# Linear attention's output projection in token halves, and the mixers' lead product one step earlier

**Profile.** The page is one execution under the profiler, slowest core; times in us unless marked ns, Lnnn a source line. Parts: engine busy times, 40 slices in busy tenths (PEclk is TensorE's granted clock), DMA queues, the critical chain, the costliest instruction groups (busy, mean ns, idle before and its releaser), DMA issues.

```text
span 2309.7 us, 28550 instructions
## 1 busy us (share of the span) xinstructions
PE 2269.6 (98%) x11640; PEld 1921.3 (83%) x11640; DVE 1077.2 (47%) x1439; ACT 888.3 (38%) x1426; POOL 274.0 (12%) x276
## 2 busy tenths in 40 slices
PE   7999999999999999999999999998999999999998
PEld 7887799988988779998788898887888888888887
DVE  4323399954433259983624252326344344342343
ACT  5122477744322257773434142323222222222232
POOL 0097200000029600000013020000000000000000
PEclk9999999999999999999999999999999999999999
DMA  6111000033311000003411101322111111124232
GB/s 202 37 55 37 1 1 1 1 137 111 92 55 55 18 1 1 1 8 121 146 60 37 64 19 37 111 73 85 53 54 47 43 54 43 47 95 150 92 127 73
DMA packets 104210, 141.48 MB, mean 61 GB/s; under 512 B 11670, under 2 KB 65094, under 8 KB 104102
## 3 DMA queue, kind: packets, MB, share of 16 engines
q1 hardware_dynamic: 104102, 139.97, 18.3%
HBM read 123.18 MB, written 16.78 MB: 61 GB/s over the span
## 4 chain that ended last, share of the span: by engine, by line
PE 94%; DVE 3%; ACT 1%; issue 1%; DMA 0%; SPq 0%; DVEq 0%; ACTq 0%
PE ps L199 24%; PE ps L201 24%; PE ps L200 24%; PE ps L970 5%; PE ps L985 3%; PE ps L986 3%; PE ps L957 2%; PE ps L958 2%; PE ps L934 1%; PE ps L228 1%; PE ps L275 1%; PE ps L921 1%; PE ps L1949 1%; PE ps L671 1%; DVE hT_lo L290 1%
## 5 line engine op out<-in xcount | busy, mean ns | idle before, releaser
L199 PE MATMUL ps<-w_hi,hT_hi 128*128 128x512 f32 (+1 forms) x1760 | 678.9, 386 | 1.8 <-DVE hT_lo L238 1.4
L201 PE MATMUL ps<-w_hi,hT_lo 128*128 128x512 f32 (+1 forms) x1760 | 672.7, 382 | 0.0
L200 PE MATMUL ps<-w_lo,hT_hi 128*128 128x512 f32 (+1 forms) x1760 | 672.3, 382 | 0.0
L183 DVE TENSOR_TENSOR w_lo<-w_raw,w_hi 128x2048 fp32r<-128x2048 f32 x89 | 207.7, 2334 | 542.1 <-ACT w_hi L167 539.6
L199 PEld LDWEIGHTS ps<-w_hi,hT_hi 128*128 128x128 f32 x1760 | 332.0, 189 | 65.7 <-DVE hT_lo L238 1.9
L201 PEld LDWEIGHTS ps<-w_hi,hT_lo 128*128 128x128 f32 x1760 | 331.9, 189 | 64.3
L200 PEld LDWEIGHTS ps<-w_lo,hT_hi 128*128 128x128 f32 x1760 | 332.0, 189 | 62.6 <-issue 0.5
L199 PE MATMUL ps<-hT_hi,w_hi 128*128 128x512 f32 x832 | 324.2, 390 | 5.0 <-DVE X L2519 2.7
L167 ACT ACTIVATE w_hi<-w_raw 128x2048 fp32r<-128x2048 f32 x71 | 135.9, 1914 | 502.2 <-PE ps L201 502.2
L201 PE MATMUL ps<-hT_hi,w_lo 128*128 128x512 f32 x832 | 323.7, 389 | 0.0
L200 PE MATMUL ps<-hT_lo,w_hi 128*128 128x512 f32 x832 | 323.7, 389 | 0.0
(11 more groups left out here) (203 smaller groups left out, 2365.0 us busy)
## 6 DMA issues: line engine op xcount, KB each, us to landing
w_raw<-in_ffn_w_up SPq DMA_DIRECT2D x44, 512.0 KB, 4.8
w_raw<-in_ffn_w_down SPq DMA_DIRECT2D x22, 1024.0 KB, 4.9
w_raw<-in_w_in SPq DMA_DIRECT2D x21, 1024.0 KB, 5.1
x_mid<-X SPq DMA_DIRECT2D x24, 512.0 KB, 2.7
w_raw<-in_gla_w_in SPq DMA_DIRECT2D x12, 1024.0 KB, 5.2
X<-in_x SPq DMA_DIRECT2D x16, 512.0 KB, 6.9
w_raw<-in_w_out SPq DMA_DIRECT2D x8, 1024.0 KB, 7.0
X<-x_mid SPq DMA_DIRECT2D x16, 512.0 KB, 7.2
```

What stands on the lines that cost most here:

```text
L183: engine.tensor_tensor(self.p.w_lo[:, slot, 0:size], self.p.w_raw[:, slot, 0:size], plane(self.p.w_hi[:, slot, 0:size]), ALU.subtract).the ...
L199: nc.tensor.matmul(out, a_hi, b_hi, start=first, stop=False)
L200: nc.tensor.matmul(out, a_hi, b_lo, start=False, stop=False)
L201: return nc.tensor.matmul(out, a_lo, b_hi, start=False, stop=last)
```

**Old kernel.**

| | before |
|---|---|
| median of 3 runs | 2314.97 us |
| the profiled execution | 2311.51 us |
| its span | 2309.7 us |
| TensorE busy | 2269.6 us (98%) |
| weight loads | 1921.3 us (83%) |
| VectorE busy | 1077.2 us (47%) |
| ScalarE busy | 888.3 us (38%) |
| chain that ended last | PE 94%, DVE 3%, ACT 1%, issue 1% |

**Task.**

```python
def first_block(x, ...):
    for l in range(2):
        h = rmsnorm(x, pre_g[l])
        proj = h @ w_in[l]                      # 2,816 columns
        ...                                     # gMLP half y_a, attention half y_b
        out = concatenate([y_a, y_b]) @ w_out[l]
        x = x + rmsnorm(out, post_g[l])
    return x

def second_block(x, ...):
    x = x + gla_mixer(rms_norm(x, norm1), ...)  # ends: (o * silu(r)) @ w_out
    x = x + conv_ffn(rms_norm(x, norm2), ...)   # begins: u = h @ w_up
    return rms_norm(x, final_norm)
```

**Patch.** In both mixers LEAD goes from 6 to 5: the lead product of tile t follows output tile t + 5 and the transposes of tile t + 1. In linear attention's output the second column group is computed by halves of the tokens: tiles 0 to 3 through both halves of the depth, then tiles 4 to 7 through the first half of the depth and through the second. The transposes follow two steps behind (TURN = 2) in a loop whose first four steps are the first-half products of tiles 4 to 7. The first feed-forward parts then wait for their own banks alone, and the transposes of the last two tiles stand behind one part each. ScalarE and VectorE work on the transposes four steps behind the tiles, and split the first feed-forward weight piece at step 4 (before, step 2).

```diff
@@ -434,6 +434,15 @@
 
         engine.wait_ge(self.lo_ready, 2)
 
+
+def pe_late_half(prog, pe, w, t, half_done):
+
+    if t < TT // 2:
+        mm = pe_wide_tile(prog, 0, TT // 2 + t, TT // 2 + t, w.slot(2))
+        if t == TT // 2 - 1:
+            mm.then_inc(half_done, 1)
+        return None
+    return pe_wide_tile(prog, 1, t, t, w.slot(3))
 
 MIXER_ORDER = [COL_Q, COL_VA, COL_U, COL_GA, COL_GB]
 MIXER_PIECES = 1 + 2 * len(MIXER_ORDER)
@@ -1323,7 +1332,7 @@
     att = Attention(prog, inp)
     sems = prog.take_phase()
     ov = x_dst.rearrange("(t p) d -> p t d", p=P)
-    TURN, LEAD = 4, 6
+    TURN, LEAD = 4, 5
 
     @block.sync
     def _(sp):
@@ -1615,7 +1624,7 @@
                 if t == 4:
                     w.ready(pe, U0 + 1)
                 v_tile(0, 1, t - 4, V_TILES[t - 4])
-        for t in (2, 3):
+        for t in (3,):
             v_tile(0, 1, t, V_TILES[t])
         for t in range(4, TT):
             pe.wait_ge(nxt.lo_done, max(2 * t + 2, 2 * TT - 4 + V_TILES[t] + 1))
@@ -2253,7 +2262,7 @@
     xv = x_src.rearrange("(t p) d -> p t d", p=P)
     ov = x_dst.rearrange("(t p) d -> p t d", p=P)
     SMALL = 2 * 16
-    TURN = 3
+    TURN = 2
 
     def banks(j, part):
 
@@ -2327,23 +2336,29 @@
         for t in range(TT):
             pe_wide_tile(prog, 1, t, t, w.slot(1)).then_inc(o_acc_ready, 1)
         w.ready(pe, 2)
-        for t in range(TT):
+        for t in range(TT // 2):
             pe.wait_ge(o_acc_free, t + 1)
-            mm = pe_wide_tile(prog, 0, t, t, w.slot(2))
-        mm.then_inc(o_half_done, 1)
+            pe_wide_tile(prog, 0, t, t, w.slot(2))
         w.ready(pe, 3)
+        for t in range(TT // 2):
+            pe_wide_tile(prog, 1, t, t, w.slot(3)).then_inc(o_acc_ready, 1)
         nxt.bank_free = lambda pe, b: pe.wait_ge(o_acc_free, TT + b + 1)
         for i in range(TT):
-            pe_wide_tile(prog, 1, i, i, w.slot(3)).then_inc(o_acc_ready, 1)
+            if i < TT // 2:
+                pe.wait_ge(o_acc_free, TT // 2 + i + 1)
+            mm = pe_late_half(prog, pe, w, i, o_half_done)
+            if mm is not None:
+                mm.then_inc(o_acc_ready, 1)
             at_tile(nxt.turn, pe, i - TURN)
         w.ready(pe, U0)
         pe.wait_ge(nxt.lo_done, TT)
+        pe.wait_ge(o_acc_free, TT + TT // 2 + 1)
+        unit_part(0, w.slot(U0), 0, 4)
+        nxt.turn(pe, TT - 2)
+        pe.wait_ge(o_acc_free, TT + TT // 2 + 3)
+        unit_part(0, w.slot(U0), 2, 4)
+        nxt.turn(pe, TT - 1)
         pe.wait_ge(o_acc_free, 2 * TT)
-        unit_part(0, w.slot(U0), 0, 4)
-        nxt.turn(pe, TT - 3)
-        unit_part(0, w.slot(U0), 2, 4)
-        nxt.turn(pe, TT - 2)
-        nxt.turn(pe, TT - 1)
         pe.wait_ge(nxt.lo_done, 2 * TT)
         unit_part(0, w.slot(U0), 1, 4)
         unit_part(0, w.slot(U0), 3, 4)
@@ -2429,7 +2444,10 @@
         for t in range(TT):
             square(0, t)
         w.split_hi(act, 3)
-        for i in range(TT + TURN):
+        for i in range(TT + TT // 2):
+            at_tile(nxt.hi, act, i - TT // 2)
+            if i == TT // 2:
+                w.split_hi(act, U0)
             if i < TT:
                 square(1, i)
                 if i == 0:
@@ -2437,9 +2455,6 @@
                 act.wait_ge(squared, TT + i + 1)
                 nc.scalar.activation(stat[:, 3, i:i + 1], stat[:, 1, i:i + 1], ACT.Sqrt,
                                      bias=stat[:, 2, i:i + 1], scale=1.0 / D).then_inc(rooted, 1)
-            if i == 2:
-                w.split_hi(act, U0)
-            at_tile(nxt.hi, act, i - TURN)
         w.split_hi(act, U0 + 1)
         act.wait_ge(cw_turned, 1)
         nc.scalar.activation(CW[:].rearrange("p j f -> p (j f)"), prog.ps[:, 0, 0:8 * FT],
@@ -2537,13 +2552,13 @@
         nc.vector.tensor_scalar(stat[:, 2, :], stat[:, 0, :], 1.0 / D, EPS, ALU.mult, ALU.add
                                 ).then_inc(based, 1)
         w.split_lo(dve, 3)
-        for i in range(TT + TURN):
+        for i in range(TT + TT // 2):
+            at_tile(nxt.lo, dve, i - TT // 2)
+            if i == TT // 2:
+                w.split_lo(dve, U0)
             if i < TT:
                 take(1, i)
-            if i == 2:
-                w.split_lo(dve, U0)
             at_tile(scale, dve, i - 1)
-            at_tile(nxt.lo, dve, i - TURN)
         w.split_lo(dve, U0 + 1)
         dve.wait_ge(cw_taken, 1)
```

**Predicted.** TensorE, busy for 98% of the span, was taken to set the end. From 2315 us, 6.6 for first waits and 2.7 for later mixer waits, less 4.2 in linear attention's output, gave 2320 us, range 2315.5 to 2325.

**After the run.** The kernel needs nearly the same time, 0.43% more.

The changed kernel takes 2324.4 us (median of 6 runs, 2323.6 to 2326.8) against 2314.5 us before (6 runs): a ratio of 1.0043, 95% interval 1.0033 to 1.0053. That is 9.9 us slower, where the terms of the forecast came to 5.1 us. The profiled execution took 2326.0 us.

What follows compares the result with a forecast made beforehand.

Steps and rivals of the forecast that it cites:

- the terms of the forecast: Whole kernel: 6.6 us for first waits and 2.7 us for later mixer waits, less 4.2 us in linear attention's output.
- the forecast's opening one: TensorE, busy 98% of the span: matrix products stay the same, only waits move, and these go straight to the time.
- The mixers were to lose 9.3 us (6.6 and 2.7): Both mixers: 6.6 us more waiting before the first lead products, plus 2.7 us as tile 7 comes later against VectorE's chain.
- linear attention's output was to gain 4.2 us: Linear attention's output: of three waits on VectorE, 2.7 and 1.2 us vanish, about 1.5 of 1.9 stays; about 4.2 us less.
- 3.3 us at each boundary for the first wait: Both mixer boundaries: first lead product waits about 5.2 us for tile 0's low halves instead of 1.90, 3.3 us more each.
- 0.9 us in the first mixer: First mixer, behind the first wait: tile 7 comes later against VectorE's chain, 0.9 us estimated from VectorE's step lengths.
- 1.8 us in the second mixer: Second mixer, behind the first wait: tile 7 comes later against VectorE's chain, 1.8 us estimated from VectorE's step lengths.
- left the clock to the range: Second mixer: a longer gap may again cost a stretch at lower granted clock (0.81 before); no size in the sum.

**Why the forecast had the direction and not the size.**

The main cause of the 9.9 us: with the lead product (the next layer's first product on a token tile) one step earlier, TensorE reaches it before VectorE has written the input that it multiplies, stands idle, and afterwards works for some microseconds at half its clock. In the first boundary the first lead product waits 5.22 us, in the second 5.21 us, where 1.90 us were waited before. With the step put back to six in both mixers and the rest of the change kept, the kernel took 2307.4 us, 0.32% under before; with the step alone changed it took 2331.5 us, 0.73% over before.

The step that failed is the forecast's opening one, that the products stay the same and only waits move: the products became slower behind the longer waits. Two terms of the sum were too small besides, one on each side, and the errors went against each other. The mixers were to lose 9.3 us (6.6 and 2.7) and lost 16.7 us, linear attention's output was to gain 4.2 us and gained 7.3 us. That the result fell inside the range, 0.6 us below its upper end, is in part luck: with a gain of 4.2 us in linear attention's output it would have been about 2327 us.

Point by point:

- The forecast gave 3.3 us at each boundary for the first wait, from the place of the low halves in VectorE's program. That held: 5.2 less 1.9 us, twice.
- It added 0.9 us in the first mixer because output tile 7 would come later against VectorE's chain. Measured: a wait of 1.06 us, on the low half of tile 3, which VectorE writes behind its work on output tile 7.
- It added 1.8 us in the second mixer, by estimates of VectorE's steps. Here the term was mis-sized: the wait on tile 3's low half is 1.16 us, and the one on the second lead weight piece 3.77 us where it had been 0.31 us, 4.6 us more together. VectorE's split of that piece was left in its program behind the low halves of tile 5, a place that served a lead product six steps behind. With the split moved ahead of them the wait was 0.84 us and the kernel took 2320.6 us in place of 2324.4.
- It left the clock to the range, as something that might cost a stretch in the second mixer, and put nothing for it into the sum. This was the larger miss. The granted clock read 0.50 in windows behind both 5.2 us waits and 0.59 behind the weight piece, and TensorE was busy 6.2 us longer in all for the same products. With 17 products of no use put into each 5.2 us wait, of which they fill 4.1 us, and the lead product no earlier, the clock read 1.00 behind them and the kernel took 2321.4 us, 3.0 us less. The Trainium skill, "TensorE: Matmul & The Clock Gate", section "What's actually happening", says that the clock is set by how busy the engine has been of late. This pair of runs agrees, 1.00 against 0.50 with nothing changed but the engine's being busy.
- Linear attention's output was to give back 4.2 us. Its three waits of 2.7, 1.9 and 1.2 us became 1.7 and 0.2 us, 3.9 us less, and the stage is 4.4 us shorter than in the first trace of before, 6.0 us shorter than in the second, in which the clock had fallen behind the 2.7 us wait. Timed alone, this half gained 7.3 us. The term was right by the trace that it was taken from, and too small in part because that trace was of an execution that lost no clock there: the stage takes 415.6, 417.1 and 417.1 us in the three traces with the old order and 411.2 us in all five with the new one.

The first terms (6.6 and 2.7 us) less 4.2 us made 5.1 us. The boundaries cost more than their waits: the first stage is 5.6 us longer (44.0 against 38.4 us), with 4.4 us of it in waits, the second 12.0 us longer (593.3 against 581.3 us), with 3.3 + 1.2 + 3.5 = 8.0 us in waits. The 1.2 and 4.0 us that remain go with the windows at the lower clock. For the first stage 1.2 us is the least, since the trace of before had lost about 1.0 us there to a fall of its own clock to 0.81; against the second trace (37.4 us) 2.2 us remain. With linear attention's 4.4 us off, these stages come to 13.2 us and not 9.9, because the two traced executions lie apart: that of before took 3.0 us less than its median, that of after 1.6 us more than its own. With six steps put back in the second mixer alone the kernel took 2313.4 us: the first boundary costs 6.0 us and the second 11.0 us.

What stays open: of the 7.3 us that linear attention's half gains (4.4 to 10.2 by the interval), traces show 4.4 to 6.0 us in that stage, and up to 1.1 us in the first boundary in an execution whose clock fell there. How often the clock falls in the executions that were timed but not traced is not known. The gain of the products of no use, 3.0 us, had been put at 4 to 5.5 us; 1.2 us of it went in slower products behind the weight piece, and why these were slower than in the changed kernel is open.

**What to carry to other kernels.**

When a consumer is moved a step earlier, move everything that it waits for: here the low halves stood behind a whole tile's chain on VectorE, and a weight split stood one step too late, and each became a wait on the engine that sets the end, 5.2 and 3.8 us. Read from the producer's timeline when it writes, not from how many steps lie between. Price a wait on TensorE with the slower products behind it, and take a second trace of the kernel before where a wait of two microseconds decides the sum.

**What the runs showed of the hardware.**

- Behind waits of 1.9 to 2.8 us the granted clock fell in some executions of the same program and not in others: 0.81 and 1.00 behind the same 1.90 us wait in two traces of the kernel before, 1.00 and 0.88 behind its 2.7 us wait. Behind 5.2 us it read 0.50 in the traced executions of the change, and of the step in the first mixer alone, and 0.63 and 0.58 over the next 6 us in the execution with the step alone. The first two microseconds of work behind a 5.2 us wait were at 0.50 in every trace that has such a wait unfilled; how long the low level lasted differed.
- 2.9 us of wait for a weight piece taken away shortened its stage by 4.8 us in the traces and the kernel by 3.8 us in the timed runs. Products that do nothing but keep TensorE busy paid for themselves, 3.0 us, though the wait that they filled stayed as long.
